# Expert chunks of a routed feed-forward: rows laid as 128 plus a rest, and a down product that yields token rows

**Profile.** The page is one execution under the profiler, slowest core; times in us unless marked ns, Lnnn a source line. Parts: engine busy times, 40 slices in busy tenths (PEclk is TensorE's granted clock), DMA queues, the critical chain, the costliest instruction groups (busy, mean ns, idle before and its releaser), DMA issues. The chain is left out here.

```text
span 1713.2 us, 29966 instructions
## 1 busy us (share of the span) xinstructions
PE 1650.3 (96%) x10554; PEld 1407.8 (82%) x10554; DVE 818.2 (48%) x2080; ACT 415.6 (24%) x883; POOL 598.0 (35%) x953
## 2 busy tenths in 40 slices
PE   7999999999999999997699999999999999999994
PEld 5867676767667686765699999999999999999994
DVE  3547666666666575667332333333333334333433
ACT  2414131313223141322122222121212221222121
POOL 1041111111102010111354454545556555555563
PEclk9999999999999999999799999999999999999997
DMA  9523605143342406075688798989999999999961
GB/s 280 192 75 123 223 22 179 66 132 113 98 147 77 168 32 201 1 210 159 218 277 260 235 307 273 304 275 304 297 304 318 310 310 325 326 313 314 321 224 42
DMA packets 168196, 357.81 MB, mean 209 GB/s; under 512 B 40246, under 2 KB 43223, under 8 KB 165208
## 3 DMA queue, kind: packets, MB, share of 16 engines
q1 hardware_dynamic: 135544, 303.11, 53.8%
q0 software_dynamic: 32608, 54.10, 11.2%
HBM read 330.18 MB, written 70.37 MB: 234 GB/s over the span
## 5 line engine op out<-in xcount | busy, mean ns | idle before, releaser
L380 POOL TENSOR_TENSOR pad<-mhalf 128x1 f32<-128x1 f32 x296 | 112.6, 380 | 910.9 <-DVE slot L1551 224.2
L1062 PE MATMUL ps<-w_out_sb,w_in_sb 128*128 128x156 f32 (+4 forms) x3072 | 394.9, 286 | 1.3 <-ACT w_out_sb L1216 1.3
L1062 PEld LDWEIGHTS ps<-w_out_sb,w_in_sb 128*128 128x128 f32 x3072 | 386.6, 190 | 1.6 <-issue 1.6
L850 PE MATMUL ps<-cols_sb,w_in_sb 128*128 128x256 f32 (+1 forms) x1728 | 363.0, 371 | 2.5 <-DVE vn L1346 1.9
L850 PEld LDWEIGHTS ps<-cols_sb,w_in_sb 128*128 128x128 f32 x1728 | 315.6, 192 | 46.4 <-issue 3.8
L1657 DVE TENSOR_TENSOR w_out_sb<-ps,w_out_sb 128x128 f32<-128x128 f32 (+4 forms) x128 | 39.4, 308 | 376.9 <-ACT w_out_sb L1229 376.9
L1229 ACT ACTIVATE w_out_sb<-ps 128x128 f32<-128x128 f32 (+4 forms) x128 | 37.2, 291 | 469.3 <-PE ps L1062 469.3
L1062 PE MATMUL ps<-w_out_sb,rows_sb 128*128 128x156 f32 (+4 forms) x1024 | 136.9, 285 | 0.0
L1074 PE MATMUL ps<-w_out_sb,w_in_sb 128*128 128x156 f32 (+4 forms) x1024 | 130.6, 289 | 1.1 <-DVE w_out_sb L1657 1.1
L1062 PEld LDWEIGHTS ps<-w_out_sb,rows_sb 128*128 128x128 f32 x1024 | 130.7, 189 | 0.0
L1074 PE MATMUL ps<-w_out_sb,cols_sb 128*128 128x156 f32 (+4 forms) x1024 | 129.9, 288 | 0.0
(11 more groups left out here) (245 smaller groups left out, 1969.8 us busy)
## 6 DMA issues: line engine op xcount, KB each, us to landing
w_in_sb<-in_w_gate SPq DMA_DIRECT2D x32, 2048.0 KB, 9.5
w_in_sb<-in_w_up SPq DMA_DIRECT2D x16, 2048.0 KB, 20.2
w_in_sb<-in_w_down SPq DMA_DIRECT2D x16, 2048.0 KB, 20.0
rows_sb<-in_w_up SPq DMA_DIRECT2D x16, 2048.0 KB, 20.7
cols_sb<-in_w_down SPq DMA_DIRECT2D x16, 2048.0 KB, 19.3
w_out_sb<-in_w_out SPq DMA_DIRECT2D x28, 1024.0 KB, 6.5
w_out_sb<-w_mixed SPq DMA_DIRECT2D x20, 1024.0 KB, 5.8
rows_sb<-in_x SPq DMA_DIRECT2D x34, 512.0 KB, 4.0
```

Of the source, the lines that this page charges most:

```text
L380: return eng.tensor_tensor(pad[:, n:n + 1], mhalf[:, 0:1], mhalf[:, 0:1], ALU.mult)
L850: mm = pe.matmul(bank[:, cc * n:(cc + 1) * n], w_in_v[:, k, col:col + P], hT[:, k, 0:n], start=(k == 0), stop=(k == KD - 1))
L1062: mm = pe.matmul(bank[:, m * CH:m * CH + size], w[:, k, f * P:(f + 1) * P], xTm[:, k, :, 0:size // 2], start=(k == 0), stop=(k == KD - 1))
```

**Old kernel.**

| what | value |
|---|---|
| time, median of 3 | 1711.56 us (1710.83 to 1712.59) |
| profiled execution | 1714.89 us, its span 1713.2 us |
| TensorE busy, whole span | 1650.3 us (96%) |
| VectorE, ScalarE, GpSimd busy | 818.2, 415.6, 598.0 us |
| from 900 to 1600 us: TensorE busy in each 100 us | 99.72 to 100.00 us, granted clock 1.00 |
| the same stretch: DMA share, rate | 0.83 rising to 1.00, 260 to 320 GB/s |

**Reference program.**

```
def expert_ffn(xb, wg, wu, wd):            # wg, wu: 1024 x 512, wd: 512 x 1024, float32
    return (jax.nn.silu(xb @ wg) * (xb @ wu)) @ wd
...
y = segment_sum(y_sorted * g_sorted[:, None], tok_sorted)    # gate, then sum of a row's two experts
x = x + y;   out = rms_norm(x, final_norm_g)
```

**Patch.** A chunk's rows lie as the first 128 and a rest of at most 52, instead of two halves. The down product takes the hidden columns as the stationary operand and the weights as the moving one, so that its result has token rows on partitions: `m0` and `m1` for the first 128 rows, `rs` for the rest as column tiles of 32 or 64 columns (at size 128 there is no rest, and `rs` is the last quarter of the columns). The tile yT and the transposes r are gone. The PSUM banks of m0, m1 and rs are those of xT0, xT1 and xT2. Index tables of a chunk are loaded by two DMAs instead of one.

More of the change, by code:

```diff
@@ L34 @@
 CH = SIZES[0]
-HF = CH // 2
+R1 = CH - P
+RT = 64
 CPE = -(-NTOK // CH)
@@ L107 @@
     ("pre", 1, [f"xT{j}" for j in PAIRS]),
-    ("chunk", 1, [f"gu{f}" for f in range(KE)] + [f"xT{j}" for j in PAIRS] + [f"y{j}" for j in PAIRS]
-     + ["r00", "r01", "r10", "r11"]),
+    ("chunk", 1, [f"gu{f}" for f in range(KE)] + [f"xT{j}" for j in PAIRS] + ["m0@xT0", "m1@xT1", "rs@xT2"]),
 ])
@@ L227, in hymba_step @@
         plan = sb("plan", [1, 2 * P + len(SIZES) + 1], I32)
[L228 to L235, removed]
+        idx_in = sb("idx_in", [P, 2, 2], U32)
+        idx_out = sb("idx_out", [P, 2, 2], U32)
+        idx_nx = sb("idx_nx", [P, 2, 2], U32)
+        idx_y = sb("idx_y", [P, 2, 2], U32)
+        idx_a = sb("idx_a", [P, 2, 1], U32)
+        tok2 = sb("tok2", [P, 2, 2])
+        offy = sb("offy", [P, 2, 1])
+        far = sb("far", [P, 2, 1])
         o = KD * DE
@@ L242, in hymba_step @@
                 for x in (w_in[:, 2 * o:3 * o], cols_m[:].rearrange("p a k n -> p (a k n)"))]
-        xg = ri[:].rearrange("p a b c -> p (a b c)")[0:HF].rearrange("p (h d) -> p h d", h=2)
+        xg = ri[:].rearrange("p a b c -> p (a b c)").rearrange("p (h d) -> p h d", h=2)
         gate_f = gate_m[:].rearrange("p i a b -> p (i a b)")
-        part = gate_f[0:HF, 0:2 * DW].rearrange("p (h d) -> p h d", h=2)
-        yfin = [gate_f[0:HF, 2 * DW:2 * DW + D], xcT[0:HF].rearrange("p a b -> p (a b)")]
+        part = gate_f[:, 0:2 * DW].rearrange("p (h d) -> p h d", h=2)
+        yfin = [gate_f[:, 2 * DW:2 * DW + D], xcT[0:R1].rearrange("p a b -> p (a b)")]
         o = 0
-        xTm = w_out[:, o:o + KD * CH].rearrange("p (k h n) -> p k h n", k=KD, h=2)
+        xTm = w_out[:, o:o + KD * CH].rearrange("p (k n) -> p k n", k=KD)
         o += KD * CH
-        hTm = w_out[:, o:o + KE * CH].rearrange("p (k n) -> p k n", k=KE)
-        o += KE * CH
+        hTm = w_out[:, o:o + KE * (P + RT)].rearrange("p (k n) -> p k n", k=KE)
+        o += KE * (P + RT)
         sg = w_out[:, o:o + KE * CH].rearrange("p (k n) -> p k n", k=KE)
         o += KE * CH
-        yT = w_out[:, o:o + KD * CH].rearrange("p (k n) -> p k n", k=KD)
-        o += KD * CH
-        ysb = w_out[0:HF, o:o + 2 * DW].rearrange("p (h d) -> p h d", h=2)
+        ysb = w_out[:, o:o + 2 * DW].rearrange("p (h d) -> p h d", h=2)
         o += 2 * DW
-        junk = w_out[0:HF, o:o + D]
+        junk = w_out[:, o:o + D]
+        half_rows = (P, R1)
         g1row = vn[0:1].rearrange("p t d -> p (t d)")
@@ L387, in size_ends @@
                           for k in range(len(SIZES))]
-        def pair(bank, size):
-            return bank[:, 0:2 * CH].rearrange("p (k n) -> p k n", n=CH)[:, :, 0:size]
+        def rest_width(size):
+            return RT // 2 if size - P <= RT // 2 else RT
         block = ctx.enter_context(nc.Block())
@@ L590, in _ @@
                     gate_up(e, i)
-                    wait_full(sp, "chunk", q + i - 2, f"y{KD // 2 - 1}")
+                    wait_full(sp, "chunk", q + i - 2, "rs")
                     down(e, i)
@@ L640, in _ @@
             nc.gpsimd.memset(fold[:], 0.0).then_inc(pool_link, 1)
-            pool.wait_ge(pool_link, 6)
+            for x in (idx_in, idx_out, idx_nx, idx_y):
+                nc.gpsimd.memset(x[:], 0).then_inc(pool_link, 1)
+            pool.wait_ge(pool_link, 10)
             made(nc.gpsimd.affine_select(out=fold[:], in_=fold[:], compare_op=ALU.not_equal, fill=1.0, base=0,
@@ L705, in load_index_at @@
             def load_index_at(row, dst, s):
-                pool.dma_start(dst[:], table[bass.ds(row, CH)].rearrange("(p h) c -> p h c", h=2)).then_inc(s, 16)
+                pool.dma_start(dst[:, 0, :], table[bass.ds(row, P)]).then_inc(s, 16)
+                pool.dma_start(dst[0:R1, 1, :], table[P:][bass.ds(row, R1)]).then_inc(s, 16)
             def gather():
-                for h in range(2):
-                    pool.indirect_dma_start(xg[:, h, :], None, h2_rows,
-                                            bass.IndirectOffsetOnAxis(ap=idx_in[:, h, 0:1], axis=0),
+                for h, n in enumerate(half_rows):
+                    pool.indirect_dma_start(xg[0:n, h, :], None, h2_rows,
+                                            bass.IndirectOffsetOnAxis(ap=idx_in[0:n, h, 0:1], axis=0),
                                             bounds_check=NTOK - 1, oob_is_err=False).then_inc(xg_loaded, 16)
@@ L720, in _ @@
             wait_full(pool, "last", 0, "o01")
-            pool.wait_ge(ix_loaded, 16)
+            pool.wait_ge(ix_loaded, 32)
             gather()
@@ L737, in _ @@
             load_index(1, idx_in, ix_loaded)
-            pool.wait_ge(ix_loaded, 32)
+            pool.wait_ge(ix_loaded, 64)
             wait_full(pool, "pre", 0, "xT3")
             gather()
-            for h in range(2):
-                pool.dma_start(idx_y[:, h, :], table[0:CH].rearrange("(p h) c -> p h c", h=2)[:, h, :]).then_inc(y_stored, 16)
+            load_index_at(0, idx_y, y_stored)
             load_index_at(NE * SLOTS, idx_out, none_loaded)
@@ L747, in fetch_rows @@
             def fetch_rows():
-                for h in range(2):
-                    pool.indirect_dma_start(part[:, h, :], None, acc,
-                                            bass.IndirectOffsetOnAxis(ap=idx_out[:, h, 0:1], axis=0),
+                for h, n in enumerate(half_rows):
+                    pool.indirect_dma_start(part[0:n, h, :], None, acc,
+                                            bass.IndirectOffsetOnAxis(ap=idx_out[0:n, h, 0:1], axis=0),
                                             bounds_check=NTOK - 1, oob_is_err=False).then_inc(part_loaded, 16)
@@ L756, in roots @@
                 carried(7 * n + 3)
-                nc.gpsimd.tensor_scalar(rstd[0:HF, 0:2], ssq[0:HF, 0:2], 1.0 / D, EPS, ALU.mult,
+                nc.gpsimd.tensor_scalar(rstd[:, 0:2], ssq[:, 0:2], 1.0 / D, EPS, ALU.mult,
                                         ALU.add).then_inc(yms_ready, 1)
                 pool.wait_ge(yms_ready, n + 1)
-                nc.gpsimd.tensor_tensor(rstd[0:HF, 0:2], rstd[0:HF, 0:2], mhalf[0:HF, 0:2], ALU.pow).then_inc(yrs_ready, 1)
+                nc.gpsimd.tensor_tensor(rstd[:, 0:2], rstd[:, 0:2], mhalf[:, 0:2], ALU.pow).then_inc(yrs_ready, 1)
             def store_rows(n, c):
@@ L766, in store_rows @@
                 carried(c)
-                for h in range(2):
-                    pool.indirect_dma_start(a["y"], bass.IndirectOffsetOnAxis(ap=idx_y[:, h, 0:1], axis=0),
+                for h, r in enumerate(half_rows):
+                    pool.indirect_dma_start(a["y"], bass.IndirectOffsetOnAxis(ap=idx_y[0:r, h, 0:1], axis=0),
                                             yfin[h], None,
@@ L778, in _ @@
             pool.wait_ge(marks_ready, 3)
-            pool.wait_ge(none_loaded, 16)
+            pool.wait_ge(none_loaded, 32)
             fetch_rows()
@@ L784, in finish @@
                 pool.wait_ge(ia_ready, q + 1)
-                for h in range(2):
+                for h, r in enumerate(half_rows):
                     pool.wait_ge(added, 2 * q + 1 + h)
                     carried(7 * q + 1 + h)
-                    pool.indirect_dma_start(acc, bass.IndirectOffsetOnAxis(ap=idx_a[:, h, 0:1], axis=0),
-                                            ysb[:, h, :], None,
+                    pool.indirect_dma_start(acc, bass.IndirectOffsetOnAxis(ap=idx_a[0:r, h, 0:1], axis=0),
+                                            ysb[0:r, h, :], None,
                                             bounds_check=NTOK - 1, oob_is_err=False).then_inc(part_stored, 16)
@@ L794, in finish @@
                 roots(q)
-                pool.wait_ge(nx_loaded, 16 * q + 16)
+                pool.wait_ge(nx_loaded, 32 * q + 32)
                 pool.wait_ge(part_stored, 32 * q + 32)
@@ L805, in finish @@
                 if more:
-                    pool.wait_ge(ix_loaded, 16 * q + 48)
+                    pool.wait_ge(ix_loaded, 32 * q + 96)
                     wait_full(pool, "chunk", q, "xT3")
@@ L821, in _ @@
             pool.wait_ge(xg_loaded, 32 * chunks + 32)
-            pool.wait_ge(nx_loaded, 16 * chunks)
+            pool.wait_ge(nx_loaded, 32 * chunks)
             pool.wait_ge(part_stored, 32 * chunks)
@@ L1044, in columns @@
                     for k in range(2):
-                        for h in range(2):
-                            at, n = k * CH + h * HF, max(size // 2, TMIN)
+                        for h, n in enumerate((P, TMIN) if size > P else (P,)):
+                            at = k * (BANK // 2) + h * P
                             mm = pe.transpose(bank[:, at:at + n], xg[0:n, h, (2 * j + k) * P:(2 * j + k + 1) * P],
@@ L1062, in chunk @@
                             mm = pe.matmul(bank[:, m * CH:m * CH + size], w[:, k, f * P:(f + 1) * P],
-                                           xTm[:, k, :, 0:size // 2],
+                                           xTm[:, k, 0:size],
```

(56 more changed lines are left out.)

**Outcome.** Run time went up by 2.0%.

| | before | after |
|---|---|---|
| time, median | 1711.34 us (1710.83 to 1712.59) | 1747.95 us (1745.09 to 1748.71) |
| ratio, 95% interval | 1 | 1.0202 [1.019, 1.0214] |
| span of the profiled execution | 1713.2 us | 1743.2 us |
| TensorE, weight loads, VectorE busy | 1650.3, 1407.8, 818.2 us | 1635.3, 1236.7, 762.4 us |

The account below looks back on a forecast made before the run. TensorE was taken as the limit in the chunk stage. Per-chunk changes (128: -0.3; 132: +1.6; 140: +1.2; 156: +0.3; 180: +0.9), times their counts, sum to about +20 us: 1731 us, range 1714 to 1750.

Parts of the forecast that it names:

- The wait ahead of the down product: Chunk stage: m0 cannot begin before ScalarE has copied xT0 out, about 2.0 us of new waiting per chunk.
- the saving by streaming: Down product and transposes back against m0, m1, rs: 2.3 us saved at 128, 0.4 at 132, 0.8 at 140, 1.7 at 156, 1.0 at 180.
- The rest (the rows beyond 128) as column tiles: New down product: overlapping column tiles take about 2.0 us at sizes 132 to 156, 3.9 us at 180.
- The other side: If the xT0 copy does not hold m0 back: about -37 us, near 1675 us; chance of faster 0.11.
- More index transfers and the later load of the down weights: Chunk stage: more index DMAs and the later release of the down weights fall into slack, adding nothing.

**Why the kernel became slower, and what the prediction had wrong.**

The main cause: the first part of the new down product was put into the PSUM bank that holds the first transposed columns of the next chunk, and ScalarE empties that bank only after two squares of 1.06 us each. TensorE, which before was idle for at most 0.28 us of each 100 us from 900 to 1600 us, stands still 1.6 to 2.1 us in each of 32 chunks, 54.9 us in all, and in five chunks its clock falls to the 1.2 GHz level behind that, 8.5 us more. With the three parts in banks that are already free, and nothing else changed, the kernel took 1678.1 us, 0.9802 of before, and the waits were gone. The kernel before with only this wait added took 1798.48 us, 1.0502 of before. Whether it helps as much to let ScalarE copy first and square later was not tried.

- **The wait ahead of the down product was forecast at 2.0 us per chunk, from where ScalarE's squares and copies stood in the old timeline. Right:** 2.08 us at size 140, where the down product begins 3.13 us after the transposes begin instead of 1.05 us. The kernel before with the wait alone shows 63.8 us of standstill, 2.0 us per chunk.
- **Direction and cause were right, the size was low: +20 us forecast, +37 us measured.** At full clock the chunks became longer by 33 us in sum, not 20. The term that was mis-sized is the saving by streaming: what the old down product and the transposes back took, less what the new product takes. It was read as the sum of the lengths of the old down product (7.89 us) and of the transposes back (1.91 us), 9.8 us at size 140. But the two groups overlap in the timeline: from the start of the one to the start of the next chunk's products is 9.47 us. With the new 8.93 us the saving is 0.54 us, not 0.8, and the chunk became 1.7 us longer where 1.2 us was forecast. Lengths of matmul groups contain the pipelined end, and starts don't. Over all sizes this makes about 9 of the 13 us. The wait, up to 2.1 us by starts and not 2.0, makes about 2 us more. The sum had no term for what comes behind the column tiles: the first record of gate products there takes 0.10 us longer (387 ns against 282 ns for the next ones), in each of the 24 chunks with a rest, 2.4 us together; why, no run shows.
- **The clock and the end of the kernel were left out, and that they nearly cancel is luck.** By the lower clock the standstills cost another 1.7 us in five chunks of the profiled execution, 8.5 us. The end, from TensorE's last product on, became 8.1 us shorter. Without that the time, 1747.95 us, would have passed the upper end of the range, 1750 us. The Trainium skill, "TensorE: Matmul & The Clock Gate", section "Part 1: The HAM clock gate (the "warmup" mystery)", says that the slow level is the default and that activity releases it. The traces agree, in that the granted clock fell from 1.00 to 0.50 behind gaps of 1.65 and 2.07 us and not at all in the chunk stage once the gaps were filled with unused products (1737.02 us with them).
- **The rest (the rows beyond 128) as column tiles was forecast at 2.0 us (32-wide) and 3.9 us (64-wide), from 64-wide tiles elsewhere in the kernel. Right:** 1.87 us (1310.54 to 1312.41) and 3.6 us. The Trainium skill, "TensorEngine Tiling (Array Packing)", section "Theoretical Speedup", gives up to 4 times for 32-wide and up to 2 times for 64-wide tiles. The trace agrees: 512-column records take 0.44 us at full width and 0.23 us as 64-wide tiles, and half as many columns take 0.060 us as 32-wide tiles, against half of 0.44 us.
- **The other side, the kernel without the wait (the three parts in banks already free), was put near 1675 us; 1678.1 us was measured,** but by a sum that was partly luck. Its 32 chunks together are shorter than before by 27.5 us where the forecast had 37 us; 16.6 us of them come from the eight chunks of 128, where there is no rest. Another 9 us, which the forecast did not have, lie at the ends: the stage starts 3.5 us earlier (829.16, not 832.68), and from TensorE's last product to the end is 18.6 us, not 24.3. The earlier start is no effect of the change: the kernel before with only the wait added, whose code up to there is the same, starts the stage at 829.03 us.
- **More index transfers and the later load of the down weights were said to fall into slack. Right:** with free banks TensorE waits for no transfer, though both are in.

The end behind the last product is shorter in the three kernels with the new rows (16.3, 18.6 and 16.4 us) than in the two with the old rows (24.3 and 21.7 us). The traces show where: from the end of the last row scatter's issue to the end of the execution it takes 10.0 us in both with the old rows and 4.0 us in all three with the new. The rest varies among kernels with the same rows (11.7 and 14.3 us old, 12.3 to 14.6 us new). Why the stretch behind the last scatter is 6 us shorter no run separates.

**What to carry to other kernels.**

When a job is moved to another buffer, look up who empties that buffer and what stands ahead of it in that engine's order: here two squares of 1.06 us on an engine that is a quarter busy cost the busy one 55 us of standstill, and a bank that was already free gave all of it back. To size what a removed stretch gives, take differences of starts, not sums of lengths, which contain the overlap. A short standstill of TensorE can cost more than its length, since the clock may be low behind it; count it with the wait.

**What the runs showed of the hardware that was not expected.**

- Standstills of TensorE of 1.6 to 2.1 us, behind a few short transposes, are enough to lower its clock, but not each time: 5 of 32 chunks in the changed kernel and 13 of 32 in the old kernel with the wait, the standstill being 1.56 to 2.07 us in all chunks of both. With the gap filled it was none. What decides which chunk is hit no run shows.
- The row transfers take a smaller share of the DMA engines' time with rows on 128 and 52 partitions instead of twice 90. The software queue, which moves them (from the page's list of queues), before:

```profile
q0 software_dynamic: 32608, 54.10, 11.2%
```

and after:

```profile
q0 software_dynamic: 34720, 54.11, 8.7%
```

These are the same bytes in more packets. Share times span is 192 us before and 196 us with the wait alone, but 152 us after and 151 us with free banks. The weights' queue, whose packets did not change, fell as well, from 922 us before to 865 us after, so the share is not the rows' own matter alone. The old kernel's DMA share was 1.00 at 320 GB/s (1400 to 1500 us), which looks like the most that the engines can move; with free banks and the new rows the stage ran at 350 GB/s with a share of 0.95 (1500 to 1600 us). Whether the number of partitions does this was not tried by itself.
